# Attention in a decoder step: ScalarE copies the transposed probabilities ahead of the newest exponential

### What does this kernel compute?

```
s = jnp.einsum('bnqgrd,bnkgd->bngrqk', qb, kb[:, :, :, 0]) * SCALE + bias
e = jnp.where(mask, jnp.exp(s - m), 0.0)          # m: the largest of each row
p = e / jnp.maximum(jnp.sum(e, axis=-1), TINY)
o = jnp.einsum('bngrqk,bnkgd->bnqgrd', p, kb[:, :, :, 1])
...
return gates[..., 0:1] * o_c + gates[..., 1:2] * o_s + gates[..., 2:3] * o_w
```

### What does the change do?

ScalarE's copy of the transposed unit `a-2` moves from behind the exponential of unit `a` to ahead of it. The waits and operands of both stay; `nk` is renamed `keys` in the copy, since the exponential behind it still uses `nk`.

```diff
@@ -1832,6 +1832,14 @@
                     i, h, br, _, nk = AT[a]
                     if br == 1 and i * NH + h + 2 < NT * NH:
                         queries_hi(i * NH + h + 2)
+                t = a - AHEAD
+                if 0 <= t < n_at:
+                    key, keys = ("TR", t), AT[t][4]
+                    full(act, key)
+                    if t >= 2:
+                        full(act, ("PV", t - 2))
+                    rows, w = (keys, NH * P) if AT[t][2] == 0 else (P, keys)
+                    free(f(PT[0:rows, t % 2, 0:w], slot(key)[0:rows, 0:w]), key)
                 if a < n_at and br == 0:
                     act.wait_ge(c_raw, i + 1)
                     f(Pm[:, a % NPM, 0:NH * nk], Pm[:, a % NPM, 0:NH * nk], ACT.Exp, scale=SC).then_inc(exp_ready, 1)
@@ -1841,14 +1849,6 @@
                     read_out(act, ("SC", a))
                     f(Pm[:, a % NPM, 0:nk], Pm[:, a % NPM, 0:nk], ACT.Exp, bias=st[:, r:r + 1], scale=-1.0,
                       accum_out=st[:, 16 + a % 8:17 + a % 8]).then_inc(exp_ready, 1)
-                t = a - AHEAD
-                if 0 <= t < n_at:
-                    key, nk = ("TR", t), AT[t][4]
-                    full(act, key)
-                    if t >= 2:
-                        full(act, ("PV", t - 2))
-                    rows, w = (nk, NH * P) if AT[t][2] == 0 else (P, nk)
-                    free(f(PT[0:rows, t % 2, 0:w], slot(key)[0:rows, 0:w]), key)
                 for key in BETWEEN.get(a, []):
                     compressed_branch(key)
```

### What does the profiler show before the change?

One profiled execution on the slowest core, in us unless ns is written; L12 is line 12 of the kernel. 1 busy time (PEld: TensorE's weight loads), 2 busy tenths in 40 slices (PEclk: granted clock), 3 DMA queues, 4 the chain that ended last, 5 costly groups with the idle time before them and its releaser, 6 DMA issues. The chain is left out here.

```text
span 2109.6 us, 29362 instructions
## 1 busy us (share of the span) xinstructions
PE 1905.9 (90%) x11796; PEld 1666.1 (79%) x11796; DVE 961.8 (46%) x2328; ACT 646.3 (31%) x1262; POOL 142.6 (7%) x211
## 2 busy tenths in 40 slices
PE   6699899677899998877989799899999999999996
PEld 4486556476788887745976667899999999999996
DVE  6936981456777655533240636323232323232325
ACT  4022212623444564553251337111111111111122
POOL 2000110301111000220000400000000000000000
PEclk9899999868999998988989999999999999999997
DMA  6050030423433000972311301111111111111102
GB/s 171 21 172 6 30 105 11 133 100 130 130 121 111 21 2 1 231 180 70 131 54 67 112 19 46 36 51 58 33 58 33 58 43 48 43 48 51 48 16 81
DMA packets 126845, 151.77 MB, mean 72 GB/s; under 512 B 12896, under 2 KB 110352, under 8 KB 120536
## 3 DMA queue, kind: packets, MB, share of 16 engines
q1 hardware_dynamic: 110648, 72.33, 11.7%
q0 software_dynamic: 14336, 72.24, 11.2%
q10 hardware_dynamic: 1728, 5.34, 0.7%
HBM read 141.75 MB, written 12.32 MB: 73 GB/s over the span
## 5 line engine op out<-in xcount | busy, mean ns | idle before, releaser
L762 PE MATMUL PS<-A 128*128 128x64 f32 (+13 forms) x3568 | 639.9, 348 | 35.8 <-issue 16.9
L762 PEld LDWEIGHTS PS<-A 128*128 128x128 f32 (+4 forms) x3568 | 463.2, 183 | 197.5 <-issue 82.3
L1630 ACT ACTIVATE A<-PS 128x256 f32<-128x256 f32 (+18 forms) x397 | 210.6, 545 | 358.5 <-PE PS L762 326.1
L766 PE MATMUL PS<-ident,A 128*128 128x128 f32 (+6 forms) x1466 | 222.5, 294 | 87.0 <-ACT A L1630 30.0
L766 PEld LDWEIGHTS PS<-ident,A 128*128 128x128 f32 (+6 forms) x1466 | 177.2, 147 | 121.3 <-issue 23.8
L2164 DVE TENSOR_TENSOR A<-A 128x16 f32<-128x16 f32 (+14 forms) x288 | 215.5, 756 | 121.3 <-ACTq L1975 58.5
L762 PE MATMUL PS<-hH,wL 128*128 128x384 f32 (+1 forms) x1056 | 226.4, 320 | 1.2 <-DVE hL L2164 1.2
L762 PE MATMUL PS<-hH,wH 128*128 128x384 f32 (+1 forms) x1056 | 226.0, 319 | 0.0
L762 PE MATMUL PS<-hL,wH 128*128 128x384 f32 (+1 forms) x1056 | 225.7, 319 | 0.0
L1630 ACT ACTIVATE A<-A,st 128x640 f32<-128x640 f32 (+9 forms) x149 | 116.8, 784 | 218.0 <-DVE st L2603 215.5
L2164 DVE TENSOR_TENSOR wL<-wRaw,wH 128x1024 fp32r<-128x1024 f32 (+2 forms) x76 | 82.2, 1082 | 205.2 <-ACT wH L1630 205.0
(11 more groups left out here) (283 smaller groups left out, 1919.5 us busy)
## 6 DMA issues: line engine op xcount, KB each, us to landing
wRaw<-in_ffn_wi SPq DMA_DIRECT2D x44, 512.0 KB, 3.8
wRaw<-in_ffn_wo SPq DMA_DIRECT2D x28, 384.0 KB, 3.0
A<-in_cache_mem_kv POOLq DMA_DIRECT2D x16, 512.0 KB, 4.2
A<-in_x_prompt SPq DMA_DIRECT2D x8, 512.0 KB, 7.3
A<-in_w_in SPq DMA_DIRECT2D x8, 512.0 KB, 10.1
A<-in_xkv SPq DMA_DIRECT2D x8, 512.0 KB, 4.1
A<-bias_by_distance POOLq DMA_DIRECT2D x8, 512.0 KB, 4.3
A<-out SPq DMA_DIRECT2D x16, 256.0 KB, 4.8
```

Of the source, the lines that this page charges most:

```text
L762: return nc.tensor.matmul(out, lhsT=lhsT, rhs=rhs, start=start, stop=stop, skip_group_check=True)
L766: return nc.tensor.transpose(out, in_, ident[b:b + n, b:b + n])
L1630: return a_.activation(out, in_, func, **kw)
```

### How long did it take before?

| what | value |
|---|---|
| time, median of 3 runs | 2109.36 us (2107.52 to 2112.32) |
| the profiled execution's own time | 2111.43 us |
| its span | 2109.6 us |
| TensorE matmul busy | 1905.9 us (90%) |
| VectorE busy | 961.8 us (46%) |
| ScalarE busy | 646.3 us (31%) |
| the stage of the attention turns | about 420 to 862 us |
| chain that ended last | PE 44%, DVE 3%, ACT 1% |

### What did the forecast say?

The prediction took TensorE, the fullest engine in the attention stage, as the bound; of 17.9 us of its waits for ScalarE (11.6 plus 6.3) it counted 12 as kept: 2109.4 - 12 = about 2097 us, range 2088 to 2106.

### Faster or slower?

New time over old: 0.9888, so faster.

| | before | after |
|---|---|---|
| median | 2109.45 us (4 runs, 2107.52 to 2112.32) | 2088.08 us (4 runs, 2087.31 to 2088.49) |
| ratio of the two, with its 95% interval | | 0.9888 [0.9868, 0.9907] |
| span of the profiled execution | 2109.6 us | 2086.6 us |
| first to last read-out of VectorE's row extreme (L2603) | 421.1 to 858.4: 437.3 us | 419.3 to 831.4: 412.1 us |

The kernel is faster by 21.4 us by the medians and by 1.1% (0.0112 x 2109.36 = 23.6 us) by the ratio; the prediction was 12.4 us. The attention turns alone became 25.2 us shorter. TensorE's and VectorE's instructions stand in the same order in both kernels; only ScalarE's differ.

The account below looks back on a forecast made before the run.

Parts of the forecast that it names:

- TensorE bounds the stage: Attention stage, 420 to 862 us: TensorE fullest, 391.66 of 442.00 us busy; winnable is the ScalarE-caused part of about 50 us idle.
- The copy about 1.4 us earlier, the exponential 0.5 us later: Sample attention turn: ScalarE's copy of transposed probabilities can begin near 784.2, about 1.4 us earlier; the exponential slips about 0.5 us.
- That slip of the exponential should cost nothing: Attention turns: the exponential's 0.5 us slip is free, since its result is transposed two turns later, 2.5 to 3 us each.
- 17.9 us of waits, 12 of them kept: TensorE's waits for ScalarE, 11.6 us at value products plus 6.3 us at transposes; 12 us counted as gain.
- The deduction for what comes back as waits for VectorE: TensorE in attention: part of the removed waits returns as waits for VectorE, so 12 of 17.9 us count as kept.
- The query copy feeds TensorE only indirectly: VectorE's 33.5 us of waiting for the query copy shrinks, as it stands behind the exponential alone; this helps TensorE only indirectly.
- The other side: Exponential, query copy and VectorE slip up to 0.83 to 1.04 us; 20 slackless turns give about 2115 us; slower by >0.2%: 0.04.

### Why the direction was right and the size was not

**The cause.** The change made the kernel 1.1% faster (ratio 0.9888, 21.4 us by the medians) because the copy of the transposed probabilities no longer stands behind the newest exponential, so TensorE's value products no longer wait for it. In the kernel of before 51 of 133 groups of these products began within 0.2 us of the end of such a copy, in the kernel after 6 (counted in the two timelines). That this copy is the main cause, and not the query copy (ScalarE's copy of a later head's queries, which came sooner by the same move), was shown by runs. With the copy ahead and the query copy held about as late behind the exponential as before, the kernel kept most of the gain, 0.9910, though VectorE waited 42.0 us for the query copy, more than the 33.5 us of before. With the query copy alone made early it had 0.9964, and with both early 0.9876.

**TensorE bounds the stage.** The prediction called TensorE the fullest engine and its idle time what could be won. The first is right, and in the seventh query tile fully so only after the change: TensorE stood idle there for 2.60 us before and 0 after. The second missed: over all turns only 8.9 of the 25.2 us won had been idle time of the matmul rows, and 16.3 us came out of the rows themselves (an estimated 5 us of them with the clock, see below). Before, the timeline of that tile shows a ring: reduction, exponential, copy, value product, its reading by VectorE, next reduction but one, 5.92 us for two turns, against 5.46 us for the same work once the copy had left it. The prediction had no ring; it saw a late copy. That the ring as a whole, and not the copy's lateness alone, set the pace is read from this timeline and was not isolated: the one run that opened it at another place (VectorE reading the value product a turn later) made TensorE wait for PSUM buffers, had a granted clock of 0.81 in place of 0.90 in the turns, and took 2202 us.

**The copy about 1.4 us earlier, the exponential 0.5 us later.** Right in the turns looked at: the copy began 0.03 us after the transposes ended (759.81), and the exponential about 0.5 us after its reduction instead of 0.05.

**That slip of the exponential should cost nothing.** Right for the most part, and probably not wholly. An extra ScalarE instruction that holds up the exponential by 0.20 us in each turn of the kernel after cost 0.35%, with an uncertainty of nearly that. TensorE's waits at the transposes of the probabilities stayed as they were with it (3.7 and 3.6 us), but the query copy stands behind the exponential, and VectorE's wait for it rose from 21.2 to 27.6 us.

**17.9 us of waits, 12 of them kept: the step that failed.** The prediction added up TensorE's recorded waits for ScalarE, 11.6 us at the value products and 6.3 us at the transposes, as the most that the change can take away, and let 5.9 us of them come back as waits for VectorE. Its reading of the transposes' waits holds: 13 of the 14 ended 0.14 to 0.15 us behind the end of a copy out of PSUM. But the term was mis-sized, and by it the forecast of 12.4 us, where 21.4 to 23.6 us were measured; the measured median (2088.08 us) stands on the lower end of the range, 2088 us, and by the ratio (0.9888 x 2109.36 = 2085.7 us) the time lies below it. The deduction for what comes back as waits for VectorE was if anything too small (10.1 us measured, from 22.8 to 32.9 us at the transposes of the samples). It was the base that was too low. The 11.6 and 6.3 us were read from the matmul rows, and these hide a part of each wait: in two turns that became 0.41 us shorter the matmul row had shown 0.17 us and the weight-load row 0.38 us. In the turns as a whole the weight loads' waits at the value products and the transposes fell from 32.8 to 4.8 us, by 28.0. Less the 10.8 us that came back at the weight loads of the samples, this would have given about 17 us.

The weight loads' busy time fell by another 6.3 us, and most of that probably goes with the clock. The granted clock stood at its lower level (1.2 GHz) for 73.6 instead of 84.5 us of the turns, and 16 transposes of 128x128 took 3.63 us at that level (from 508.98 us in the kernel of before) and 1.97 us at 2.4 GHz (from 517.98 us). By these numbers 10.9 us of work moved to the higher level save about 5 us, which is an estimate; no run isolated it. It is not a gain of the whole kernel: over the whole execution the lower level took 225.0 us in both kernels, and the part behind the turns took 4.0 us longer with more time at it. In the seventh query tile, at full clock in both, 3.94 us were won, and the matmul rows' waits for ScalarE there had been 2.6 us.

The Trainium skill says in "Perfetto Trace Analysis", section "Identifying the Most-Contended Engine", that matmul busy time is no good measure of the distance to the engine's limit, since matmuls are pipelined, and names the busy share of the weight loads as a better one. This case's trace agrees: while the turns lost 25.2 us, the idle time of the matmul rows fell by 8.9 us and that of the weight-load rows by 18.9.

**The query copy feeds TensorE only indirectly.** Right in kind and not priced: made early alone it is worth 0.36%, about 7.6 us, in the order of before, and only 0.1 to 0.2% together with the early copy of the probabilities. The two gains overlap; both lie on the way from one reduction to the next but one, which would explain it but was not tested.

**The other side.** The prediction's rival, that the slipped exponential would hold up the query copy and VectorE and end at 2115 us, did not come about. The extra instruction makes it likely that the path exists, at some 7 us for its delay.

### What carries over to other kernels?

Where an engine works its instructions in the order of the program, as ScalarE did in these traces, put the short operation whose input is ready and whose result the fullest engine wants next ahead of the operation that waits for another engine; each of them can be far from busy (ScalarE was busy 196.5 of 438.9 us here) and the order still costs 1%. Price TensorE's waits by the weight-load rows as well as by the matmul rows, and look for a ring by following one buffer through two turns: if every row begins where the last one ended, what is taken out of it can be worth more than the idle time recorded at one engine. Before moving a read-out later, count the PSUM buffers: with four in turn, one turn of delay cost 4.2%; half of what it added to the turns was time without a matmul row, half lay in the matmul rows under a lower granted clock. Compare the time at the lower clock level before calling a difference between two stages the edit's.

### What had not been expected of the hardware

- A wait of TensorE shows at two lengths: 0.17 us at the matmul and 0.38 us at the weight load of the same value product, 0.28 and 0.39 us at a transpose, where the weight load's wait moreover names no engine.
- A ScalarE copy of 128x128 took 0.29 us by its row but held the next instruction up by 0.20 us only (704.07 to 704.27 us); the rows of neighbours overlap by 0.09 us.
- Sixteen transposes in a row took 3.63 us at a granted clock of 1.2 GHz and 1.97 us at 2.4 GHz, while the matmul row of a single one only went from 0.42 to 0.27 us. The length of one row understates what the clock costs, since neighbouring rows overlap (a row began every 0.21 us at the lower level).
